# Filling every step of layer one's attention with projections, high parts on ScalarE, later transposes at the layer seam

## The diff under test

Projections of layer one are laid out anew: steps 8, 18, 19, 38 and 39 get some, and the pieces of K3, V and Q3 get step ranges of their own. For the blocks 6 to 13 the high part is made by ScalarE instead of GpSimd, and the low part one step later (by VectorE for block vB, by GpSimd for the others). Both engines follow the new order of splits. At the seam, the transposes for layer two run two output units behind their rows' residual instead of one (`f - 7`), and the last four blocks of `w_out` get their high parts one unit earlier. The inverse root of a single tile takes four small VectorE operations instead of five. The padding, which a matmul with `ones` and `pad_bc` adds to the scores of branch A, is not touched.

```diff
@@ -189,14 +189,17 @@
 V_FIRST = [v_pieces(0, 0, HT[0]), None]
 spread(0, k_pieces(0, 0), -2, -2)
 spread(0, q_pieces(0), -1, -1)
-spread(0, k_pieces(0, 1) + q_pieces(1), 0, 7, KC - 1)
+spread(0, k_pieces(0, 1) + q_pieces(1), 0, 8, KC - 1)
 spread(0, k_pieces(0, 2) + v_pieces(0, 1, [0, 1, 2, 3]) + q_pieces(2), 9, 17)
-spread(0, k_pieces(0, 3) + v_pieces(0, 1, [4, 5, 6, 7]) + q_pieces(3), 20, 27)
+spread(0, k_pieces(0, 3), 18, 20)
+spread(0, q_pieces(3, [0]), 21, 21)
+spread(0, v_pieces(0, 1, [4, 5, 6, 7]), 22, 25)
+spread(0, q_pieces(3, [1]), 26, 27)
 QB0 = kv_pieces(0) + qb_pieces(0, 0)
 spread(0, QB0[:-1], 28, 36)
 spread(0, QB0[-1:], 37, 37)
-spread(0, qb_pieces(0, 1), 40, 44)
-spread(0, z_pieces(0), 45, 61)
+spread(0, qb_pieces(0, 1), 38, 43)
+spread(0, z_pieces(0), 44, 61)
 V_FIRST[1] = v_pieces(1, None, HT[1])
 QA = [add_piece(1, "QA", half, 0, [("qA", 2 * half), ("qA", 2 * half + 1)], [7]) for half in range(2)]
 spread(1, QA, -2, -2)
@@ -269,12 +272,18 @@
                 for w in PIECES[n].blocks:
                     FIRST_USE[w] = s
 
+EARLY = 6
 
 SPLIT_AT = [{}, {}]
-for n, s in ((6, 1), (7, 3), (8, 7), (9, 9), (10, 15), (11, 20), (12, 26), (13, 27), (14, 29), (15, 31), (16, 37), (17, 38),
+for n, s in ((6, 3), (8, 6), (9, 10), (7, 13), (10, 15), (11, 19), (12, 26), (13, 26), (14, 29), (15, 31), (16, 35), (17, 36),
              (18, 41), (19, 42), (20, 46), (21, 47), (22, 49), (23, 50), (24, 52), (25, 53), (26, 56), (27, 58), (28, 60)):
     SPLIT_AT[0].setdefault(s, []).append(n)
 LATE0 = 29
+IN_A = range(EARLY, 14)
+LOW_AT = [{}, SPLIT_AT[1]]
+for s, some in SPLIT_AT[0].items():
+    for n in some:
+        LOW_AT[0].setdefault(s + (n in IN_A), []).append(n)
 LATE1 = W[1, "ab", 0]
 BEFORE1 = W[1, "kA", 1]
 
@@ -288,7 +297,6 @@
     if whole(n):
         continue
     SPLIT_AT[1].setdefault(max(FIRST_USE[n] - 2, -2), []).append(n)
-EARLY = 6
 
 
 def release_step(n):
@@ -440,12 +448,13 @@
         OUT0_LATE = range(NW - 4, NW)
 
         def hi_engine(n):
-            return "act" if n <= 1 or n in OUT0_LATE or (n >= BEFORE1 and n % 2) else "pool"
+            return "act" if n <= 1 or n in IN_A or n in OUT0_LATE or (n >= BEFORE1 and n % 2) else "pool"
 
         def lo_engine(n):
-            return "dve" if n <= 1 or (n >= BEFORE1 and n % 2) else "pool"
-
-        SPLIT_ORDER = [n for n in range(BEFORE1) if not whole(n)] + [n for s in sorted(SPLIT_AT[1]) for n in SPLIT_AT[1][s]]
+            return "dve" if n <= 1 or n == W[0, "vB", 0] or (n >= BEFORE1 and n % 2) else "pool"
+
+        SPLIT_ORDER = [*range(EARLY), *(n for s in sorted(SPLIT_AT[0]) for n in SPLIT_AT[0][s]),
+                       *(n for n in range(LATE0, BEFORE1) if not whole(n))] + [n for s in sorted(SPLIT_AT[1]) for n in SPLIT_AT[1][s]]
         NTH = {n: i for i, n in enumerate(SPLIT_ORDER)}
 
         def so_far(engine, n):
@@ -795,7 +804,9 @@
                             corners(h)
                     if l == 0:
                         for n in SPLIT_AT[l].get(s, ()):
-                            split(n)
+                            split_hi(n)
+                        for n in LOW_AT[l].get(s, ()):
+                            split_lo(n)
 
             steps(0)
             for n in range(LATE0, NW + 4):
@@ -1018,8 +1029,8 @@
                         mm = mm3(o_psum(0, f), [v[:, k, rows] for v in mg[0]], w_side(W[0, "out", 4 * half], 4, k),
                                  k == 0, k == KC - 1)
                     mm.then_inc(o_done, 1)
-                    if f >= 6:
-                        h_transposes(1, f - 6)
+                    if f >= 7:
+                        h_transposes(1, f - 7)
 
             def keep_busy(times):
 
@@ -1047,8 +1058,8 @@
             gates_and_branches()
             out_products()
             for i, n in enumerate(V_FIRST[1]):
-                if i == 1:
-                    h_transposes(1, 4)
+                if i in (1, 2):
+                    h_transposes(1, 2 + i)
                 piece(n, 0, KC)
             steps(1)
 
@@ -1300,17 +1311,18 @@
             for f, (c, tiles) in enumerate(O_UNITS[0]):
                 act.wait_ge(x_new, f + 1)
                 squares(1, tiles[0], 512 * c, 512, c)
-                if f in (2, 3):
-                    split_hi(NW - 8 + 2 * f)
-                    split_hi(NW - 7 + 2 * f)
+                if f in (1, 2):
+                    split_hi(NW - 6 + 2 * f)
+                    split_hi(NW - 5 + 2 * f)
                 if f >= 5:
                     root(ROOT1 + f - 5)
-                if f >= 6:
-                    h_hi(1, f - 6)
+                if f >= 7:
+                    h_hi(1, f - 7)
             for i, n in enumerate(V_FIRST[1]):
                 evac_hi(n)
-                if i == 0:
-                    h_hi(1, 4)
+                if i < 2:
+                    h_hi(1, 3 + i)
+                if i == 1:
                     act.activation(warm[:, 1:2], warm[:, 0:1], ACT.Exp)
             steps(1)
 
@@ -1326,7 +1338,7 @@
 
         @block.vector
         def _(dve):
-            n_steps = [0]
+            n_roots = [0]
             a0, a1 = ang[:, 0, :], ang[:, 1, :]
             tn, tn_i = turns[:, :], turns_i[:, :]
 
@@ -1378,14 +1390,16 @@
                 dve.wait_ge(ms_in, i + 1)
                 dve.tensor_scalar(ms, ms, 1 / D, EPS, ALU.mult, ALU.add).then_inc(ms_done, 1)
                 dve.wait_ge(rt_done, i + 1)
-                for j, ins in enumerate((
-                        lambda: dve.reciprocal(y, rms[:, l, at_]),
-                        lambda: dve.tensor_tensor(t, y, y, ALU.mult),
-                        lambda: dve.tensor_tensor(t, t, ms, ALU.mult),
-                        lambda: dve.tensor_scalar(t, t, -0.5, 1.5, ALU.mult, ALU.add),
-                        lambda: dve.tensor_tensor(y, y, t, ALU.mult))):
+                square = (lambda: dve.tensor_scalar(t, y, y, ms, ALU.mult, ALU.mult),) if len(tiles) == 1 else (
+                    lambda: dve.tensor_tensor(t, y, y, ALU.mult),
+                    lambda: dve.tensor_tensor(t, t, ms, ALU.mult))
+                scale = (lambda: dve.tensor_scalar(y, y, t, None, ALU.mult)) if len(tiles) == 1 else (
+                    lambda: dve.tensor_tensor(y, y, t, ALU.mult))
+                for ins in (lambda: dve.reciprocal(y, rms[:, l, at_]), *square,
+                            lambda: dve.tensor_scalar(t, t, -0.5, 1.5, ALU.mult, ALU.add), scale):
+                    n_roots[0] += 1
                     ins().then_inc(rs_done, 1)
-                    dve.wait_ge(rs_done, 5 * i + j + 1)
+                    dve.wait_ge(rs_done, n_roots[0])
 
             def over_rms(l, i):
                 t = HT[l][i]
@@ -1575,7 +1589,7 @@
                         p_lo(units[s - LAG_T])
                     for b in GATE_AT[l].get(s, ()):
                         gating(l, b)
-                    for n in SPLIT_AT[l].get(s, ()):
+                    for n in LOW_AT[l].get(s, ()):
                         split_lo(n)
 
             inverse_root(0)
@@ -1640,12 +1654,13 @@
                 residual(5 + i)
                 inverse_root(ROOT1 + i)
                 over_rms(1, i)
-                if i > 0:
-                    h_lo(1, i - 1)
+                if i > 1:
+                    h_lo(1, i - 2)
             for i, n in enumerate(V_FIRST[1]):
                 evac_lo(n)
-                if i == 0:
-                    h_lo(1, 4)
+                if i < 2:
+                    h_lo(1, 3 + i)
+                if i == 1:
                     dve.tensor_copy(h7[:, :, :], flat(4 % 2).rearrange("p (k s) -> p k s", k=KC)).then_inc(h7_set, 1)
             steps(1)
 
```

More of the change, by code:

```diff
@@ L152, in k_pieces, with q_pieces @@
     return [add_piece(l, "K", p, i, [("kA", p)], [None]) for i in parts or range(3 if l == 0 else 2)]
-def q_pieces(p):
-    return [add_piece(0, "Q", p, i, [("qA", p)], [None]) for i in range(2)]
+def q_pieces(p, parts=(0, 1)):
+    return [add_piece(0, "Q", p, i, [("qA", p)], [None]) for i in parts]
 def kv_pieces(l):
```

## What the kernel has to compute

```python
for l in range(2):                                   # SEQ = D = 1024, 8 heads of 64
    h = rmsnorm(x, norm_g[l])
    qa, ka, va, za, qb, kb, vb, zb, ga, gb = split(h @ w_in[l])
    ya = chunked_relbias_attention(qa, ka, va, rel_bias[l])    # 8 chunks of 64 to the left
    ya = (ya * silu(za)) @ w_a_out[l]
    yb = sliding_window_sink_gqa(rope(qb), rope(kb), vb, sinks[l])  # 1 chunk to the left, 2 kv heads
    yb = (yb * silu(zb)) @ w_b_out[l]
    x = x + (sigmoid(ga) * ya + sigmoid(gb) * yb) @ w_out[l]
return rmsnorm(x, final_g)
```

## Where the time went without the edit

| What | Value |
|---|---|
| Time, median of 3 runs | 803.92 us (802.86 to 819.64) |
| Profiled execution: its time, span of its slowest core (3) | 805.38 us, 803.6 us |
| Spans of the 8 cores | 796.0 to 803.6 us |
| Granted TensorE clock of the cores, mean of full speed | 0.982 to 0.991 |
| TensorE matmuls busy | 763.7 us (95%) |
| TensorE weight loads busy | 725.6 us (90%) |
| VectorE, ScalarE, GpSimd busy | 395.1, 290.7, 293.6 us (49%, 36%, 37%) |
| Weight blocks, from issue to landing (median) | 4.4 us |
| High part on GpSimd, on average | 1133 ns |
| Low part on GpSimd, on average | 2409 ns |

### Profiler output for the unedited kernel

The page is one execution under the profiler, slowest core; times in us unless marked ns, Lnnn a source line. Parts: engine busy times, 40 slices in busy tenths (PEclk is TensorE's granted clock), DMA queues, the critical chain, the costliest instruction groups (busy, mean ns, idle before and its releaser), DMA issues.

```text
span 803.6 us, 12790 instructions; the slowest of 8 cores (796.0 to 803.6 us)
## 1 busy us (share of the span) xinstructions
PE 763.7 (95%) x5004; PEld 725.6 (90%) x5004; DVE 395.1 (49%) x992; ACT 290.7 (36%) x696; POOL 293.6 (37%) x278
## 2 busy tenths in 40 slices
PE   8899999899899899998999999999889999979986
PEld 7899999899899799998999999998768889968875
DVE  4864675655577796777411111112166145653322
ACT  4624655544455555555211111111213135433302
POOL 1404552222531655859454441760640033111000
PEclk9999999999999999999999999999999999999999
DMA  8224215202010131111122220325602063445790
GB/s 263 82 82 163 86 44 148 70 28 70 27 46 10 52 106 53 53 54 53 53 79 80 80 79 21 116 75 178 237 5 95 8 236 119 139 165 183 258 319 26
DMA packets 25117, 81.15 MB, mean 101 GB/s; under 512 B 3777, under 2 KB 3777, under 8 KB 25058
## 3 DMA queue, kind: packets, MB, share of 16 engines
q1 hardware_dynamic: 25058, 80.34, 30.7%
HBM read 79.76 MB, written 5.82 MB: 106 GB/s over the span
## 4 chain that ended last, share of the span: by engine, by line
PE 84%; DVE 8%; ACT 2%; POOL 2%; issue 2%; DMA 1%; DVEq 0%; ACTq 0%; POOLq 0%
PE acc L811 19%; PE acc L812 19%; PE acc L813 19%; PE acc L856 6%; PE acc L943 3%; PE acc L928 3%; PE acc L903 2%; PE acc L1088 2%; PE acc L1077 2%; PE acc L898 2%; PE acc L916 1%; PE acc L901 1%; DMA w_raw<-weights 1%; PE acc L949 1%; PE acc L932 1%
## 5 line engine op out<-in xcount | busy, mean ns | idle before, releaser
L811 PE MATMUL acc<-hTb,w_hi 128*128 128x320 f32 x576 | 179.1, 311 | 1.1 <-DVE k L1421 0.7
L813 PE MATMUL acc<-hTb,w_lo 128*128 128x320 f32 x576 | 178.6, 310 | 0.0
L812 PE MATMUL acc<-hTb,w_hi 128*128 128x320 f32 x576 | 178.6, 310 | 0.0
L716 POOL TENSOR_TENSOR w_lo<-w_raw,w_hi 128x1024 fp32r<-128x1024 f32 x59 | 142.1, 2409 | 4.9
L710 POOL TENSOR_SCALAR w_hi<-w_raw 128x1024 fp32r<-128x1024 f32 x59 | 66.8, 1133 | 139.1 <-DMA w_raw<-weights 133.1
L811 PEld LDWEIGHTS acc<-hTb,w_hi 128*128 128x128 f32 x576 | 108.8, 189 | 1.6 <-issue 1.0
L812 PEld LDWEIGHTS acc<-hTb,w_hi 128*128 128x128 f32 x576 | 108.9, 189 | 0.0
L813 PEld LDWEIGHTS acc<-hTb,w_lo 128*128 128x128 f32 x576 | 108.7, 189 | 0.0
L765 POOL TENSOR_SCALAR s<-s,small 128x640 f32<-128x640 f32 (+1 forms) x48 | 37.5, 782 | 154.9 <-DVE small L1516 154.9
L811 PE MATMUL acc<-w_hi,hTb 128*128 128x256 f32 (+1 forms) x256 | 77.4, 302 | 0.5 <-DVE hTb L1399 0.3
L813 PE MATMUL acc<-w_hi,hTb 128*128 128x256 f32 (+1 forms) x256 | 76.7, 300 | 0.0
(11 more groups left out here) (209 smaller groups left out, 1564.9 us busy)
## 6 DMA issues: line engine op xcount, KB each, us to landing
w_raw<-weights SPq DMA_DIRECT2D x108, 512.0 KB, 4.4
bias<-bias_dram SPq DMA_DIRECT2D x16, 320.0 KB, 4.0
xt<-x SPq DMA_DIRECT2D x8, 512.0 KB, 11.5
bias_dram<-ext_dram SPq DMA_DIRECT2D x1, 2560.0 KB
xr<-x SPq DMA_DIRECT2D x5, 512.0 KB, 9.5
wo_raw<-weights SPq DMA_DIRECT2D x4, 512.0 KB, 9.8
wx_raw<-weights SPq DMA_DIRECT2D x4, 512.0 KB, 9.7
bias_dram<-ext_dram SPq DMA_DIRECT2D x1, 1600.0 KB
```

The lines of the kernel that those rows point to most:

```text
L716: pool.tensor_tensor(lo, raw, hi.bitcast(F32), ALU.subtract).then_inc(lo_pool, 1)
L811: pe.matmul(dst, stat[0], mov[0], start=first, stop=False)
L812: pe.matmul(dst, stat[0], mov[1], start=False, stop=False)
L813: return pe.matmul(dst, stat[1], mov[0], start=False, stop=last)
```

## On the chip

The edit saved 1.3% of the run time.

The changed kernel takes 792.61 us (792.11 to 793.10, four runs). The ratio to the kernel before is 0.9866, with a 95% interval of 0.9842 to 0.9890: 1.34% faster, or 10.8 us of 803.9. Runs in which the cores of one die ran at a lower clock and took longer are left out everywhere. The forecast was 785 us, 19 us less, with a range of 780 to 793 us; the measured time lies at the upper end of the range.

What follows compares the result with a forecast made beforehand. TensorE, busy 95% of the span, was taken to set the time, its matmul total an unchanged floor. Closing all gaps would give 14.0 idle + 6.8 clock = 20.8 us; not all was expected, so 785 us, range 780 to 793.

Steps and rivals of the forecast that it cites:

- the seam: Between the layers: w_out's late low part costs 2.1 us, the first transpose 3.9 us, with 1.8 us of clock.
- the empty steps 18 and 19: Around 155 us, TensorE waits for the softmax chain: 2.1 us idle plus 1.4 us of clock to win.
- a few tenths: Inverse root of the norm: the shorter root chain was to give a few tenths of a microsecond.
- perhaps 1.5 us of the gap at kB stays: Around 206 us: of 2.1 us idle plus 1.8 of clock, 1.5 us stays behind ScalarE's wait for a 5.07 us load.
- 3.8 us plus 1.8: Around 265 us, steps 38 and 39 empty, turns wait for rotary work: 3.8 us idle plus 1.8 us of clock.
- The sum: All four places together, if all gaps close: 14.0 us idle + 6.8 us clock = 20.8 us.
- The counter-case: Attention: load-stopped ScalarE delays exponentials; two gaps of some 3.8 us plus 1.5 us; about 792 us; chance within 2%: 0.31.

## Afterwards

### Why the prediction was wrong

The main cause of the outcome: nearly the whole measured gain lies at the seam of the two layers, where TensorE waited 2.1 us for a low part of `w_out` and 3.9 us for the first normed rows; the new layout of the attention, from which the forecast took the larger part, brings little. The seam's edits alone (transposes one output unit later, the last high parts of `w_out` one unit earlier) make the kernel before 1.15% faster (9.2 us), the whole change 1.34% (10.8 us). The shorter root chain (the inverse root of the norm) alone gives 0.54% (4.3 us), and together with everything that the change does to the attention 0.63% (5.1 us), so that the attention adds 0.7 us there. Beside the seam's edits, the attention and the root chain together add 1.5 us. Neither stands clear of the intervals, which are some 2 us to either side. The forecast was about 11.5 us from the attention and 7.8 us from the seam.

The attention gained little because it lost elsewhere what it won. In the mean of the eight cores it won 1.8 us of idle time at the empty steps 18 and 19 and 2.4 us at the turns, and lost 2.0 us at kB (the block of branch B's keys) and 1.2 us late in branch B; of its 16 half-clock stretches on eight cores, which cost 1.7 us each, 7 remain. That makes about 3 us for a mean core (an estimate from these counts), of which the time of the slowest core shows half or less.

- **The seam was right.** The forecast said that splitting `w_out` earlier closes a wait of 2.1 us and that one more output unit of 5.5 us covers a wait of 3.9 us, and with the clock it counted 7.8 us. Both waits are gone on all cores. The 9.2 us measured have an interval of 7.1 to 11.4 us, which holds the forecast.
- **The root chain was mis-sized: "a few tenths", measured 4.3 us alone.** Its small VectorE operations had both inputs in SBUF and lasted up to 2.21 us instead of 0.16, because each ended only with GpSimd's operation beside it. In the new form, with a scalar as second input, they take 0.15 to 0.28 us beside GpSimd. The changed kernel closes the wait of the transposes twice over, by this and by the additional unit, so the two gains do not add up.
- **The step that failed most, at kB, the block of branch B's keys and the one after it (vB, its values), whose parts TensorE's next projection needs: "perhaps 1.5 us of the gap at kB stays", of 2.1 us plus 1.8 us of clock.** The forecast looked for the remainder in ScalarE's wait for the load; ScalarE stood idle for no load there, on any core. GpSimd's low part of kB did come behind the probabilities as foreseen, and ended 1.9 us into the gap. What ended the gap was the low part of vB that the change gives to VectorE, which the forecast put at nothing: it waited until GpSimd had finished kB's, and took 3.13 us instead of 1.22. The gap is 3.1 us, with half clock behind it on seven of eight cores, where before it was 1.1 us on average with half clock on one. With kB's low part moved one step ahead, VectorE took 1.23 us and the gap was 1.2 us. With both low parts on GpSimd it was 4.3 us and the kernel 3 to 4 us slower. So VectorE saved 1.2 us of the gap (4.3 to 3.1), half of the 2.4 us that a low part on GpSimd takes.
- **The turns (the transposes of the rotated queries and keys, in steps 36 to 44): "3.8 us plus 1.8" were counted as won.** Filling steps 38 and 39 did what was said to the one long wait (2.75 to 0.58 us), but the short waits ahead of the other turns are no matter of empty steps: 3.3 us of 5.7 remain. One of them (1.15 us) has an operation with two SBUF inputs ahead of it that took 1.03 us instead of 0.42, beside a low part on GpSimd. Thinner steps at the end of branch B added 1.2 us of waits for branch B's output.
- **The sum was taken from the slowest core alone.** Only that core lost 1.8 us of clock at kB and at the turns; on the other seven neither happened. The forecast said that the other cores may have less to give back, but put no price on it.
- **The counter-case came out by number, not by mechanism.** The forecast's way to the other side was ScalarE, stopped on loads, with about 792 us; 792.61 us were measured. In the changed kernel ScalarE stood idle before none of the high parts of the blocks 6 to 13, on any core, and the half clock behind kB followed VectorE's wait. The thinner steps did open gaps, at kB and late in branch B. That the number agrees is luck.
- **What was not foreseen and helped:** all eight cores fell to half clock after the 2.2 us gap at the end of the attention; in the changed kernel none did, after a gap of the same length. This goes with the attention's layout: with the seam's edits alone seven cores still fell, with the root chain alone all eight, with the attention and the root chain one. Why the layout matters there is not shown. In layer two, whose attention the change leaves as it was, five cores fell instead of eight, with the same idle time.

The Trainium skill, page "SBUF — State Buffer", section "Who interferes with whom", states that a VectorE instruction with two SBUF inputs contends with a GpSimd instruction that reads SBUF; its section "Summary: rules for kernel authors" adds that the second one to issue blocks until the first has finished. The traces agree: VectorE's low part ended 1.08 us after GpSimd's, and the one-element operations of the kernel before ended within 0.1 us of GpSimd's.

Open remains how much of the time the collision at kB costs. With kB's low part moved one step ahead the median core is 2.7 us faster (784.4 against 787.1 us), but the kernel takes 792.25 us against 792.61, and against the kernel before it is 1.55% faster instead of 1.34%, within the intervals. The slowest of eight cores sets the time, and in that run's trace it was 8.4 us behind the second fastest, by three half-clock stretches and a longer wait for weights in layer two. What makes one core fall to half clock and another not, after the same idle time, was not tried.

### What to carry to other kernels

Before work is moved from GpSimd to VectorE to run beside GpSimd, see whether its operation has both inputs in SBUF; if so it runs after the GpSimd operation, and the place to gain is to set the two apart in time or to read one input from PSUM or as a scalar. (A VectorE product of 128x512 with one input in PSUM took 0.68 us beside GpSimd's low part and 0.69 us without.) A VectorE operation on one element per partition that lasts 2 us in the trace is such a wait, though the engine counts as busy and the chain of waits names no other engine. And with eight cores, sum the gaps over all cores before a gap of the slowest one is put into a forecast.

### What the runs showed of the hardware

- VectorE's duration can hold a wait: the same 128x1024 low part took 1.22 us alone and 3.13 us beside GpSimd's; a product of one element per partition 0.16 and 2.21 us. With its second input as a scalar the latter took 0.21 us beside GpSimd.
- The same gap of about 2.2 us at the end of the attention was followed by half clock on 8 of 8 cores before, on none after, on 3 of 8 with kB's low part moved ahead, on 6 of 8 with vB's low part on GpSimd, on 7 of 8 with the seam's edits alone, on 8 of 8 with the root chain alone, and on 1 of 8 with the attention and the root chain.
- Around kB, a gap of 4.3 us brought about 6.8 us at half clock on six cores and 3.4 us on two, one of 3.1 us about 3.4 us on seven cores and none on one.
